# Group loop rolled up, S5 input-matrix loads moved to another queue, one side step of group 0 moved

## The diff under test

Groups 1 to 6 become three passes of a loop on each of the four engines, with two groups in its body, so the group number is a register value in waits and addresses. The four loads of `bb5` go from ScalarE's queue (behind steps 15, 18, 21 and 24 of group 7) to SyncE's queue (behind the loads of chunks 24 and 26 of group 7 and 0 and 2 of the tail). In group 0 side step 6 goes from chunk 10 to chunk 9, 7 from 11 to 10; 8 stays at 11.

```diff
-STEPS0 = {8: (2, 3), 9: (4, 5), 10: (6,), 11: (7, 8), 12: (9, 10), 13: (11, 12), **{t: (t - 1,) for t in range(14, 25)},
+STEPS0 = {8: (2, 3), 9: (4, 5, 6), 10: (7,), 11: (8,), 12: (9, 10), 13: (11, 12), **{t: (t - 1,) for t in range(14, 25)},
...
 # SyncE
-            for g in range(1, 7):
-                iteration(g)
+            with sp.Fori(0, 3) as i:
+                iteration(i * 2 + 1)
+                iteration(i * 2 + 2)
...
+            def b_load(k, g2):
+
+                sp.wait_ge(sem("y2_ready"), NG)
+                v = a[('s5_b_re', 's5_b_im')[k]][0].rearrange("(g p) n c -> g n p c", g=2)[g2]
+                sp.dma_start(bb5[g2 * S5N:(g2 + 1) * S5N, k], v).then_inc(sem("b_landed"), 16)
...
+                if t in (24, 26):
+                    b_load(0, (t - 24) // 2)
                 if t in (25, 27):
                     c_load(0, (t - 25) // 2)
...
+                if z in (0, 2):
+                    b_load(1, z // 2)
                 if z in (1, 3):
                     c_load(1, z // 2)
...
 # ScalarE (VectorE and TensorE: the same loop)
-            for g in range(1, 7):
-                iteration(g, g % 2)
+            with act.Fori(0, 3) as i:
+                iteration(i * 2 + 1, 1)
+                iteration(i * 2 + 2, 0)
...
-            def b_load(k, g2):
-
-                act.wait_ge(sem("y2_ready"), NG)
-                v = a[('s5_b_re', 's5_b_im')[k]][0].rearrange("(g p) n c -> g n p c", g=2)[g2]
-                act.dma_start(bb5[g2 * S5N:(g2 + 1) * S5N, k], v).then_inc(sem("b_landed"), 16)
-
             for t in range(28):
                 split_at(7, t)
                 side_work(t, 7, 1, True, False)
-                if t in (15, 18, 21, 24):
-                    b_load((t - 15) // 6, (t - 15) // 3 % 2)
```

More of the change, by code:

```diff
@@ L1632, in iteration @@
                     side_work(t, g, par, True, True)
-            for g in range(1, 7):
-                iteration(g, g % 2)
+            with dve.Fori(0, 3) as i:
+                iteration(i * 2 + 1, 1)
+                iteration(i * 2 + 2, 0)
             pr = lambda k: pr5[:, k, :]
@@ L2306, in iteration @@
                     side_work(t, g, par, True, True)
-            for g in range(1, 7):
-                iteration(g, g % 2)
+            with pe.Fori(0, 3) as i:
+                iteration(i * 2 + 1, 1)
+                iteration(i * 2 + 2, 0)
             def sum_squares():
```

## What the kernel has to compute

```python
proj = rms_norm(x) @ w_in                  # 2048 -> z, xbc, dt, u, g_a, g_b
xbc = silu(causal_conv(xbc))               # 8 groups of 8 heads
y, ssm_new = ssd_chunked(xs, dt, a, bm, cm, ssm0)
y_a = rms_norm((y + xs * d) * silu(z)) @ w_ssm_out
# S5: 128 groups, 64 states, 16 channels
bbar = q(lambda, step) * (b_re + i * b_im)
s = scan(a_bar, bbar @ u);  y5 = Re(c @ s) + d * u
y_b = glu(gelu(y5) @ w_glu)
x = x + rms_norm((sigmoid(g_a) * y_a + sigmoid(g_b) * y_b) @ w_out)
x = x + rms_norm((silu(g) * v) @ w_down)   # g, v = rms_norm(x) @ w_up
```

## Where the time went without the edit

| | |
|---|---|
| time, median of 3 (lowest, highest) | 2514.08 us (2512.67 to 2514.42) |
| profiled execution, its own time | 2512.67 us |
| its span in the profile | 2510.8 us |
| TensorE busy (PE) | 2491.6 us, 99% |
| VectorE busy (DVE) | 1667.2 us, 66% |
| ScalarE busy (ACT) | 1119.8 us, 45% |
| SyncE's DMA queue (q1) | 432.67 MB, 57.9% of 16 engines' span |
| ScalarE's DMA queue (q10) | 13.56 MB, 2.2% |
| code loads (q8, q14) | 1.70 MB and 0.44 MB, 0.3% and 0.1% |
| TensorE's granted clock, mean | 0.997 |

### Its profile

One profiled execution on the slowest core, in us unless ns is written; L12 is line 12 of the kernel. 1 busy time (PEld: TensorE's weight loads), 2 busy tenths in 40 slices (PEclk: granted clock), 3 DMA queues, 4 the chain that ended last, 5 costly groups with the idle time before them and its releaser, 6 DMA issues.

```text
span 2510.8 us, 51252 instructions
## 1 busy us (share of the span) xinstructions
PE 2491.6 (99%) x19657; PEld 2451.8 (98%) x19657; DVE 1667.2 (66%) x3142; ACT 1119.8 (45%) x1776; POOL 19.9 (1%) x41
## 2 busy tenths in 40 slices
PE   9999999999999999999999999999999999999998
PEld 9999999999999999999999999999999999999998
DVE  7787878878787867689885665565555555544443
ACT  6554544545454444544253333453333333333332
POOL 1000000000000001000000000000000000000000
PEclk9999999999999999999999999999999999999999
DMA  7576666657666598344567667455555555565453
GB/s 219 164 217 184 199 189 183 197 174 223 184 194 194 178 231 221 99 138 157 145 186 209 199 198 217 156 163 167 167 163 164 166 164 164 164 204 164 154 164 122
DMA packets 656190, 448.38 MB, mean 179 GB/s; under 512 B 71192, under 2 KB 645928, under 8 KB 654912
## 3 DMA queue, kind: packets, MB, share of 16 engines
q1 hardware_dynamic: 622656, 432.67, 57.9%
q10 hardware_dynamic: 33376, 13.56, 2.2%
HBM read 409.35 MB, written 36.76 MB: 178 GB/s over the span
## 4 chain that ended last, share of the span: by engine, by line
PE 96%; DVE 3%; ACT 1%; issue 1%; DMA 0%; ACTq 0%; POOL 0%; DVEq 0%; POOLq 0%
PE acc L2074 28%; PE acc L2075 28%; PE acc L2076 28%; PE side L2061 3%; PE side L2407 1%; PE side L2251 1%; PE side L2167 1%; PE side L2239 1%; PE side L2442 1%; PE side L2443 1%; PE side L2427 1%; DVE w_lo L1325 1%; PE side L2084 0%; ACT w_hi L806 0%; PE side L2385 0%
## 5 line engine op out<-in xcount | busy, mean ns | idle before, releaser
L1325 DVE TENSOR_TENSOR w_lo<-raw,w_hi 128x1024 fp32r<-128x1024 f32 (+2 forms) x692 | 830.3, 1208 | 632.6 <-ACT w_hi L806 630.2
L806 ACT ACTIVATE w_hi<-raw 128x1024 fp32r<-128x1024 f32 (+2 forms) x692 | 716.6, 1045 | 989.1 <-PE acc L2076 956.4
L2074 PE MATMUL acc<-h_hi,w_hi 128*128 128x288 f32 x3472 | 1039.2, 299 | 1.8 <-DVE w_lo L1325 1.8
L2076 PE MATMUL acc<-h_hi,w_lo 128*128 128x288 f32 x3472 | 1024.3, 295 | 0.0
L2075 PE MATMUL acc<-h_lo,w_hi 128*128 128x288 f32 x3472 | 1024.0, 295 | 0.0
L2074 PEld LDWEIGHTS acc<-h_hi,w_hi 128*128 128x128 f32 x3472 | 652.7, 188 | 6.3 <-issue 3.3
L2075 PEld LDWEIGHTS acc<-h_lo,w_hi 128*128 128x128 f32 x3472 | 653.1, 188 | 2.9
L2076 PEld LDWEIGHTS acc<-h_hi,w_lo 128*128 128x128 f32 x3472 | 651.9, 188 | 0.0
L2076 PE MATMUL acc<-f_hi,w_lo 128*128 128x288 f32 x704 | 207.9, 295 | 0.0
L2075 PE MATMUL acc<-f_lo,w_hi 128*128 128x288 f32 x704 | 207.8, 295 | 0.0
L2074 PE MATMUL acc<-f_hi,w_hi 128*128 128x288 f32 x704 | 207.7, 295 | 0.0
(11 more groups left out here) (378 smaller groups left out, 2856.2 us busy)
## 6 DMA issues: line engine op xcount, KB each, us to landing
raw<-in_w_in_dram SPq DMA_DIRECT2D x512, 256.0 KB, 3.3
raw<-in_w_ffn_up_dram SPq DMA_DIRECT2D x352, 256.0 KB, 3.4
raw<-in_w_ffn_down_dram SPq DMA_DIRECT2D x160, 256.0 KB, 2.9
raw<-in_w_ssm_out_dram SPq DMA_DIRECT2D x128, 256.0 KB, 4.5
raw<-in_w_glu_dram SPq DMA_DIRECT2D x128, 256.0 KB, 3.5
h<-in_state_ssm_dram SPq DMA_DIRECT2D x64, 256.0 KB, 4.6
out_ssm_sample_dram<-h SPq DMA_DIRECT2D x64, 256.0 KB, 3.2
raw<-in_w_out_dram SPq DMA_DIRECT2D x64, 256.0 KB, 3.2
```

Source lines behind the costliest of these rows:

```text
L806: copy = lambda out, in_, **k: nc.scalar.activation(out, in_, ACT.Copy, **k)
L1325: tt(w_lo[:, slot, 0:n], raw[:, slot, 0:n], w_hi[:, slot, 0:n].bitcast(F32), ALU.subtract).then_inc(lo_ready, 1)
L2074: mm(o_, wh, xh[:, kt, :], start=first and i == 0, stop=False)
L2076: done = mm(o_, wl, xh[:, kt, :], start=False, stop=last and i == n - 1)
```

## Timing with the edit

New time over old: 1.0061, so slower.

| | before | changed |
|---|---|---|
| time, median of 5 (lowest, highest) | 2513.97 us (2512.67 to 2514.42) | 2529.77 us (2523.93 to 2531.01) |
| profiled execution, its own time | 2512.67 us | 2531.79 us |
| its span | 2510.8 us | 2529.9 us |
| TensorE busy | 2491.6 us | 2497.7 us |
| code loads, q14 | 54 packets, 0.44 MB | 81 packets, 0.66 MB |

The ratio is 1.0061, interval 1.0046 to 1.0076: the change made the kernel 0.6% slower, 15.8 us by the medians.

The account below looks back on a forecast made before the run. The prediction took TensorE to set the time, busy 110.00 of 110.00 us in the group stage. Its terms, -1.5 + 2.5 + 0.5 for jumps, gave about +1.5 us on 2514.08: 2515.5 us, range 2511 to 2527.

Parts of the forecast that it names:

- the B loads: Four loads near the group stage's end, moved off ScalarE's queue: -1.5 us gained, +2.5 us lost in the sum.
- one late chunk: B loads issued later, beside C loads and in line with weights: a late weight chunk costs TensorE an estimated 2 to 5 us.
- The gain on the B loads: Near the B loads, with these off ScalarE's queue: about 1.5 us could return.
- two unexplained waits: ScalarE near the end of the B loads: 7.0 us lost in them, besides 2.1 us on a weight chunk.
- The moved side step: Step 6 of group 0, a chunk earlier: order alone, 0 us.
- The jumps back: Loops over groups, two jumps back per engine: 0.5 us in the sum.
- Up to 5 us for a much longer body: Group loops: allowance above the 0 us put on loops, if the body is much longer than the up-projection's.
- the priced case: Up-projection, already a loop on every engine: TensorE busy 250.00 of 250.00 us, so loops put at 0 us.
- The strongest rival: Group stage: register waits eat VectorE's 22.65 us spare, splits late, six groups lose 3 us each, 2532 us; slower overall 0.28.

## Review

### Why the prediction was wrong

The prediction was about no change, 2515.5 us with a range of 2511 to 2527 us, and 0.28 on slower. Measured: 2529.77 us against 2513.97. Three of its terms were too small, and together they are the whole loss: with the B loads back on ScalarE's queue, the side steps back in their places and TensorE's groups written out, the kernel took 2513.73 us, 0.9996 of before.

**The main cause: the B loads (the S5 input matrices) on SyncE's queue, put at about +1 us (a gain of 1.5, a loss of 2.5), cost 7.3 us.** With these four loads alone put back on ScalarE's queue the changed kernel took 2522.52 us instead of 2529.77. The prediction named the mechanism (later, beside the C loads, in line with the weights), but counted one late chunk, at an estimated 2 to 5 us for which it named no row. It did not ask how long SyncE would be held: the two loads of a weight chunk right behind a B load took 3.0, 4.6, 5.8 and 7.7 us to issue, and SyncE's timeline shows them one after another, so with B loads only 7 to 9 us apart the delays added up. ScalarE, which rounds each chunk, waited 16.8 us for chunks to land. Then TensorE stood for 8.4 us. In its timeline (start, length, idle before):

```profile
953.10 0.30 PE L2080 MATMUL acc<-y_lo,w_hi 128*128 128x288 f32 x1
953.23 0.29 PE L2081 MATMUL acc<-y_hi,w_lo 128*128 128x288 f32 x1
961.93 0.61 PE L2079 MATMUL acc<-y_hi,w_hi 128*128 128x288 f32 x1 [8.40 <-ACT uo L817]
962.33 0.44 PE L2080 MATMUL acc<-y_lo,w_hi 128*128 128x288 f32 x1
962.57 0.44 PE L2081 MATMUL acc<-y_hi,w_lo 128*128 128x288 f32 x1
962.81 0.44 PE L2079 MATMUL acc<-y_hi,w_hi 128*128 128x288 f32 x1
```

TensorE did not stop because it had no weights. The chunk it stood before, the second of the tail, was ready at 949.2 us, when VectorE finished its remainder. What it lacked was accumulators: ScalarE had still to copy two of them to `uo`, and each copy stands in ScalarE's order behind the split of a chunk three further on, which had not landed:

```profile
947.92 1.23 DVE L1329 TENSOR_TENSOR w_lo<-raw,w_hi 128x1024 fp32r<-128x1024 f32 x1 [1.11 <-ACT w_hi L817]
```

```profile
956.61 1.06 ACT L817 ACTIVATE w_hi<-raw 128x1024 fp32r<-128x1024 f32 x1 [2.79 <-DMA raw<-in_w_ssm_out_dram]
...
958.53 0.41 ACT L817 ACTIVATE uo<-acc 128x288 f32<-128x288 f32 x1
960.52 1.06 ACT L817 ACTIVATE w_hi<-raw 128x1024 fp32r<-128x1024 f32 x1 [1.58 <-DMA raw<-in_w_ssm_out_dram]
961.49 0.39 ACT L817 ACTIVATE uo<-acc 128x288 f32<-128x288 f32 x1
```

So the three chunks of lead did not cover a late load, because other work that TensorE needs waits in line behind it.

Matmuls start every 0.13 us ahead of the stop and every 0.24 us behind it: the clock had gone from 2.4 to 1.2 GHz, and 960 to 970 us shows 0.62 granted. That slice has 42 matmuls in 8.07 us busy, where the 78 per 10 us of an undisturbed slice would give 63; the 21 missing are an estimated 2.7 us. The wait grew by 6.9 us (8.4 less the 1.5 of before), and 6.9 + 2.7 = 9.6 us is close to the 9.4 us by which this stretch grew. The clock's part was in no term of the sum.

The Trainium skill, DMA: Bandwidth & Descriptors, section Issuing engines are not separate DMA queues, says that a second issuing engine only saves issue time, usually small beside the transfer. By that rule the move would change little. Here the issue time is what counted: with the B loads at the same late times but on ScalarE's queue the kernel took 2524.76 us, 5.0 us less, and the longest issue of a weight load in that stretch was 2.6 us instead of 5.8. The measurement decides. The queue alone is not all of it either: with the loads left on SyncE's queue, but 10 to 13 us apart and from 900.5 us on, the kernel took 2523.07 us. The Trainium skill, on the same page, section Queues, rings and completion order, says that a DMA engine takes the descriptors of one ring in order. The trace fits that: what is held up longest stands behind a B load on the same queue, for 5.8 us on SyncE's in the changed kernel and for 3.5 us on ScalarE's in the kernel before.

**The gain on the B loads, put at 1.5 us, did not come.** ScalarE's two unexplained waits of 7.0 us are gone in the changed kernel, but ScalarE then waited 16.8 us for weight chunks. The trace of before shows what the two waits were: a store that ScalarE issues behind a B load on its own queue took 3.50 and 3.23 us to issue, where three others of its kind beside them took 0.4 us. The first:

```profile
916.88 0.60 ACTq L1036 DMA_DIRECT2D bb<-in_s_b_im_dram  x1
...
918.24 3.50 ACTq L988 DMA_DIRECT2D u_scratch<-uo  x1
921.84 1.06 ACT L806 ACTIVATE w_hi<-raw 128x1024 fp32r<-128x1024 f32 x1 [3.63 <-issue]
```

So the price of issuing behind a B load could be read before the change. That those waits had cost TensorE 1.5 us is not shown: with the B loads early on SyncE's queue ScalarE had no such wait, and TensorE still waited 1.5 us for `uo`.

**The moved side step, put at 0 us ("order alone"), cost 2.6 us.** With the table of steps alone put back the kernel took 2527.14 us instead of 2529.77. Behind chunk 9, TensorE comes to step 6 one chunk earlier, while VectorE still works at step 4: it waits 2.5 us for `offe`, a tile of that step. Its clock then falls, to a mean of 0.91 over 100 to 120 us, and group 0's state copy is 4.2 us late. On an engine that is never idle, order alone is free only if what it now reaches earlier is ready. The trace of before would have told:

```profile
104.20 0.68 DVE L1472 TENSOR_TENSOR offe<-xdt,gtv 32x512 f32<-32x512 f32 x1
```

```profile
106.40 1.02 PE L2199 MATMUL side<-xw,btok 128*128 128x512 f32 x2
```

`offe` is done at 104.9 us and TensorE begins step 6 at 106.4 us. A chunk earlier (24 matmuls at 0.13 us, some 3.2 us) it would be an estimated 1.7 us too early.

**The jumps back, put at 0.5 us, cost 3.4 us.** With TensorE's groups alone written out the kernel took 2526.42 us instead of 2529.77; the profile shows 1.6 and 2.0 us of idle time at the two jumps, waiting for nothing that it shows. "Up to 5 us for a much longer body" was said, but not put into the sum. The up-projection, taken as the priced case, has 8 chunks of 24 matmuls in its body; two groups have some 1,800 matmuls (902 in 110 us). The code loads on queue q8 fit a cost of TensorE's own jumps: 108 packets in every kernel here whose TensorE loops over the groups, 104 in the kernel before and in the two with TensorE's groups written out. The Trainium skill, Runtime: NRT & Kernel Launch, section Instruction fetch mechanics, says that a taken branch out of the instructions at hand must fetch before it goes on, and that TensorE holds 2,048 instructions. Two jumps with idle time on the long loop and none on the short one agree with that. The down-projection's loop, with 24 chunks in its body, shows no idle time either; no run here tried a body between that and two groups.

**The strongest rival, that register values in waits would eat VectorE's spare time (2532 us), did not happen,** and that its figure is close is chance. With the loop left on SyncE, ScalarE and VectorE and the three causes taken out, VectorE is busy 87.25 us in 110, as before, and the time is that of before.

The parts by the medians (7.3, 2.6 and 3.4 us) sum to 13.2 us; all three together gave 16.0 us. Single runs of the changed kernel go from 2523.93 to 2531.01 us and overlap with those of each kernel with one part undone, so the landmarks of the profiles show the parts more sharply: 9.4, 4.2 and 4.1 us of a span that is 19.1 us longer. The 1.4 us left are about what the clock takes by itself at one more place. TensorE waits 1.8 us for `w_lo` at 1293 us in the kernel before, and 1.9 us at 1311 us in the changed one. The 25 us around it read, before first:

```profile
1275.00:1300.00 25.00, 23.15 (x175) 22.92 (x174) 19.02 (x32) 13.24 (x28) 0.00 (x0) 1.00 0.59 173
```

```profile
1293.00:1318.00 25.00, 23.09 (x163) 22.85 (x162) 19.40 (x32) 13.17 (x29) 0.00 (x0) 0.93 0.59 165
```

At a clock of 0.93 instead of 1.00, 25 us are an estimated 1.8 us of work short, and the lateness grows by 1.6 us there. Why the clock falls at this wait in one kernel and not in the other stays open. It differs between runs of one kernel too: its mean was 0.994 or 0.995 in the runs of the changed kernel from 2529.71 to 2531.79 us and 0.997 in the one of 2523.93 us.

### What to carry to other kernels

Before a load moves to the queue that feeds the critical ring, look at how long whatever is issued behind it takes to issue where it stands now, and how far apart the moved loads would be; then look what else stands in line behind the wait for a late chunk, as the ring's lead does not cover that. Move them early and spread them, or leave them elsewhere. Before a side step is moved ahead on a full TensorE, find when its last input is ready. A loop is worth its jumps only where they are hidden: price them from a loop with a body as long, and roll up the engines with slack while the one that sets the time stays written out.

### What was not expected of the hardware

- After 8.4 us without work TensorE ran its matmuls at half the rate (one per 0.24 us instead of 0.13), and after a wait of 2.5 us the clock granted in the 20 us around it was 0.91. A short wait does not always cost that: after 2.9 us at the same place, in the kernel with the B loads early on SyncE's queue, the clock stayed at 1.00 and group 0's copy came 3.5 us late instead of 4.2.
- A jump back over a body of two groups cost TensorE 1.6 and 2.0 us of idle time; ScalarE lost 2.5 us at the first of them.
- Behind one 256 KB B load, SyncE needed up to 5.8 us to issue a single weight load, where the longest of the same matrix's loads took 1.5 us in the kernel before, and the longest of all weight loads 2.3 us. ScalarE's store behind a B load took 3.2 to 3.5 us there.
